# One program for latents, own queries and both attentions, with query weights loaded during the feed-forward stage

### What is the reference?

```python
def mla_project(h, pos, w_in, qg, w_uq, kvg, w_uk):
    u = h @ w_in
    cq, ckv, kr = jnp.split(u, [Q_LORA, Q_LORA + KV_LORA], axis=-1)      # 384, 256, 64
    q = (rmsnorm(cq, qg) @ w_uq).reshape(B, S, N_HEADS, QK_NOPE + QK_ROPE)   # 8 heads, 128 + 64
    q_nope, q_rope = q[..., :QK_NOPE], rope(q[..., QK_NOPE:], pos)
    c_kv = rmsnorm(ckv, kvg)
    k_rope = rope(kr, pos)
    q_lat = jnp.einsum('bshn,lhn->bshl', q_nope, w_uk)
    return q_lat, q_rope, c_kv, k_rope
def mla_attend(q_lat, q_rope, c_kv, k_rope, q_pos, k_pos):
    s = (einsum('bqhl,bkl->bhqk', q_lat, c_kv) + einsum('bqhr,bkr->bhqk', q_rope, k_rope)) * SM_SCALE
    p = jax.nn.softmax(jnp.where(mask, s, -jnp.inf), axis=-1)
    return jnp.einsum('bhqk,bkl->bqhl', p, c_kv)
# a sample group attends to 4096 paged past rows (cache_kv_latent, cache_k_rope) and its own 4
y = y + rmsnorm(mla_output(...), mix_post_gain)
f = swiglu_ffn(rmsnorm(y, ffn_pre_gain), w_gate, w_up, w_down)       # 1024 -> 2816 -> 1024
y = y + rmsnorm(f, ffn_post_gain)
```

### Which lines change?

The query program and the attention program become one block: the functions now return programs for each engine, called one after the other, with waits on single results in place of the barrier. The memory that their buffers use is laid out by hand so that attention takes over what the queries used. The rope and query weights, the page table, the swap matrix, the own cosines and sines and the key cosines are loaded in the feed-forward program, after its last down product, into memory of its hidden and down-weight buffers. In the new program the key rotations come first on TensorE, the query rope parts are added before the latent queries are kept, the sum of the rotated key moves from VectorE to GpSimd, and the gathers are as before. In the own layer the first gate and up products are made in two parts: the old residual's part, then the attention's part, accumulated in the same bank.

```diff
@@ ffn_stage: sync
-            for n in range(2, BLOCKS + QC):
+            for n in range(2, BLOCKS):
+                stream.load(sp, n)
+            sp.wait_ge(down_done, len(down_tiles))
+            sp.dma_start(k.w_pair[:], t["w_uq_rope"]).then_inc(k.w_pair_landed, 16)
+            sp.dma_start(k.pages[:], t["pages"]).then_inc(k.index_landed, 16)
+            sp.dma_start(k.offset[:], t["run_offset"]).then_inc(k.index_landed, 16)
+            sp.dma_start(k.swap[:], t["rope_swap"]).then_inc(k.swap_landed, 16)
+            sp.dma_start(k.w_uq[:], t["w_uq_nope"]).then_inc(k.w_uq_landed, 16)
+            sp.dma_start(k.own_cos[:], t["own_cos"]).then_inc(k.own_rope_landed, 16)
+            sp.dma_start(k.own_sin[:], t["own_sin"]).then_inc(k.own_rope_landed, 16)
+            sp.dma_start(k.cos[:], t["rope_cos"]).then_inc(k.cos_landed, 16)
+            for n in range(BLOCKS, BLOCKS + QC):
                 stream.load(sp, n)
@@ latents and queries: tensor
-            query_norm.sum(pe, 0)
-            for norm in key_norms:
-                norm.sum(pe, 0)
-            for n in range(HEADS // 2):
-                product(n)
-            pe.wait_ge(swap_landed, 16)
-            for g in range(GROUPS):
-
-                pe.wait_ge(key_norms[g].root_set, 1)
-                pe.matmul(rot[g][:, 0:c.widths[g]], swap[:], raw[:, c.groups[g]], start=True, stop=True).then_inc(rotated, 1)
-            for n in range(HEADS // 2, SWAPS):
-                product(n)
+        pe.wait_ge(k.swap_landed, 16)
+        for g in range(GROUPS):
+            pe.matmul(rot[g][:, 0:c.widths[g]], k.swap[:], raw[:, c.groups[g]], start=True, stop=True).then_inc(rotated, 1)
+        query_norm.sum(pe, 0)
+        pe.wait_ge(query_norm.root_set, 1)
+        for norm in key_norms:
+            norm.sum(pe, 0)
+        for n in range(SWAPS):
+            if n == RING - 1:
+                pe.wait_ge(key_norms[GROUPS - 1].root_set, 1)
+            product(n)
@@ latents and queries: sync
+        sp.dma_start(sin, t["rope_sin"]).then_inc(sin_landed, 16)
+        sp.dma_start(k.w_ukT[:], t["w_uk_turned"]).then_inc(k.w_uk_landed, 16)
...
@@ the block, one for both
+    def queries_done(eng):
+        eng.wait_ge(key_set, 1)
+        eng.wait_ge(rope_set, 3)
+        eng.wait_ge(sin_set, GROUPS)
+        eng.wait_ge(kept, len(uses))
+        for x in range(RING):
+            eng.wait_ge(*kept_by(len(items) - 1 - x))
...
+            queries.tensor(pe)
+            attention.tensor(pe)
@@ own layer: tensor
                     if f == 0 and k % (DC // 2) == 0:
+                        pe.wait_ge(operand_scaled, k // (DC // 2) + 1)
+                    elif f == 1 and k % (DC // 2) == 0:
                         pe.wait_ge(operand_set, k // (DC // 2) + 1)
-                    mm = pe.matmul(bank[f % 2][:, 0:N], w[s][:, k, j * P:(j + 1) * P], operand[:, k, :], start=(k == 0), stop=(k == DC - 1))
+                    mm = pe.matmul(bank[f % 2][:, 0:N], w[s][:, k, j * P:(j + 1) * P], (operand if f else mixed)[:, k, :],
+                                   start=(f > 0 and k == 0), stop=(k == DC - 1))
...
+            pe.wait_ge(old_gained, 1)
+            old_half("gate", w_gate, gate_bank)
+            old_half("up", w_up, up_bank).then_inc(old_read, 1)
             for f in range(FC):
@@ own layer: vector
             dve.wait_ge(mixed_set, BANKS)
-            dve.wait_ge(old_gained, 1)
             for h, part in enumerate(HALVES):
                 dve.tensor_tensor(mixed[:, part, :], mixed[:, part, :], across(part), ALU.mult).then_inc(operand_scaled, 1)
+            dve.wait_ge(old_gained, 1)
+            dve.wait_ge(old_read, 1)
+            for h, part in enumerate(HALVES):
                 dve.wait_ge(operand_scaled, h + 1)
                 dve.tensor_tensor(operand[:, part, :], operand[:, part, :], mixed[:, part, :], ALU.add).then_inc(operand_set, 1)
```

More of the change, by code:

```diff
@@ L1 @@
 from contextlib import ExitStack
+import math
 import numpy as np
@@ L1796, in attention_stage @@
-def attention_stage(nc, c, own, t, k):
+    sem = lambda n: nc.alloc_semaphore(n)
+    space = Space(flat)
+    by_cos, by_sin, sin = space.take(TOKENS), space.take(TOKENS), space.take(TOKENS)
+    q_nope, q_raw, q_by_cos, q_by_sin = (space.take(n * OWN_TOKENS).rearrange("p (h n) -> p h n", n=OWN_TOKENS)
+                                         for n in (HEADS, HEADS // 2, HEADS // 2, HEADS // 2))
+    rot, bank, ring = [banks.scores[:, g * 512:g * 512 + GW] for g in range(GROUPS)], banks.turn, [banks.scores[:, 3 * 512:4 * 512], banks.attended, banks.work]
@@ new lines, in latent_and_query_programs @@
+    totals = [bank[0][:, 0:GW], bank[1][:, 0:GW], ring[RING - 1][:, 0:GW]]
+    key_norms = [Norm(nc, ctx, c, f"keys{g}", [(g, "plain", c.acc, LC, ROW_KVN, k.latent)],
+                      (space.take(LC * GW), space.take(GW)), totals[g]) for g in range(GROUPS)]
+    query_norm = Norm(nc, ctx, own, "queries", [(0, "plain", own.acc, QC, ROW_QN, own.acc)],
+                      (space.take((QC + 1) // 2 * 2 * OWN_TOKENS), space.take(OWN_TOKENS)), total=bank[0][:, GW:GW + OWN_TOKENS])
+    rotated, key_set = sem("key_turned"), sem("key_set")
@@ new lines, in latent_and_query_programs @@
+    cos_set, sin_set = sem("key_by_cos_set"), sem("key_by_sin_set")
+    turned, kept, sin_landed = sem("latent_turned"), sem("latent_kept"), sem("key_sin_landed")
+    runs_set = sem("run_numbers_set")
+    done = sem("query_done")
+    item_kept = {"act": sem("query_kept_act"), "dve": sem("query_kept_dve")}
+    q_cos_set, zeroed, rope_set = sem("q_by_cos_set"), sem("q_rope_zeroed"), sem("q_rope_set")
+    raw = c.acc[:, LC, :]
+    uses = []
+    for i in range(0, QT, 2):
+        uses.append(([(k.latent[:, l, (i + j) * P:(i + j + 1) * P], P, (LC * j + l) * P) for j in range(2) for l in range(LC)],
+                     P, 2 * KV_LORA, k.rows[:, i:i + 2, :].rearrange("p a d -> p (a d)")))
@@ new lines, in latent_and_query_programs, with kept_by @@
+    uses.append(([(k.latent[:, l, SEQ:TOKENS], P, l * P) for l in range(LC)], SAMPLE, KV_LORA, k.new_rows[:]))
+    items = [(("rope", p), "act") for p in range(HEADS // 2)]
+    items += [(("nope", h), "act") for h in range(HEADS)]
+    items += [(("swap", p), "dve") for p in range(HEADS // 2)]
+    items += [(("latent", h), ("act", "dve")[h % 2]) for h in range(HEADS)]
+    SWAPS, LATENTS = HEADS // 2 + HEADS, HEADS + HEADS
+    def kept_by(n):
+        who = items[n][1]
+        return item_kept[who], sum(w == who for _, w in items[:n + 1])
@@ new lines, in tensor, with product @@
+    def tensor(pe):
+        def product(n):
+            (what, i), _ = items[n]
+            b = ring[n % RING]
+            if n >= RING:
+                pe.wait_ge(*kept_by(n - RING))
+            if what == "rope":
+                if i == 0:
+                    pe.wait_ge(k.w_pair_landed, 16)
+                    pe.wait_ge(query_norm.scaled, 1)
+                for x in range(QC):
+                    mm = pe.matmul(b[:, 0:OWN_TOKENS], k.w_pair[:, x, i, :], own.acc[:, x, :], start=(x == 0), stop=(x == QC - 1))
+            elif what == "nope":
+                if i == 0:
+                    pe.wait_ge(k.w_uq_landed, 16)
+                at = i * NOPE
+                for x in range(QC):
+                    mm = pe.matmul(b[:, 0:OWN_TOKENS], k.w_uq[:, x, at:at + NOPE], own.acc[:, x, :], start=(x == 0), stop=(x == QC - 1))
+            elif what == "swap":
+                pe.wait_ge(*kept_by(place(("rope", i))))
+                mm = pe.matmul(b[:, 0:OWN_TOKENS], k.swap[:], q_raw[:, i, :], start=True, stop=True)
+            else:
+                if i == 0:
+                    pe.wait_ge(k.w_uk_landed, 16)
+                pe.wait_ge(*kept_by(place(("nope", i))))
+                for l in range(LC):
+                    mm = pe.matmul(b[:, l * OWN_TOKENS:(l + 1) * OWN_TOKENS], k.w_ukT[:, i, l * P:(l + 1) * P], q_nope[:, i, :],
+                                   start=True, stop=True)
+            mm.then_inc(done, 1)
+        pe.wait_ge(k.swap_landed, 16)
[9 more added lines that the diff above has]
+            product(n)
+        for n in range(SWAPS, LATENTS):
+            product(n)
+        for n, (sources, out_rows, _, _) in enumerate(uses):
+            pe.wait_ge(key_norms[(0, 1, 2, 2, 2)[n]].scaled, 1)
+            if n >= 2:
+                pe.wait_ge(kept, n - 1)
+            for src, rows, at in sources:
+                mm = pe.transpose(bank[n % 2][0:out_rows, at:at + rows], src, c.ident[0:rows, 0:rows])
+            mm.then_inc(turned, 1)
+            for x in (2 * n, 2 * n + 1):
+                if LATENTS + x < len(items):
+                    product(LATENTS + x)
@@ new lines, in keep @@
+    def keep(eng, who, copy, a, b):
+        for n in range(a, b):
+            (what, i), keeper = items[n]
+            if keeper != who:
+                continue
+            out = ring[n % RING]
+            eng.wait_ge(done, n + 1)
+            if what == "rope":
```

(182 more changed lines are left out.)

835 lines of the change are left out of this document (314 added, 521 removed).

### What does the profiler show before the change?

One profiled execution on the slowest core, in us unless ns is written; L12 is line 12 of the kernel. 1 busy time (PEld: TensorE's weight loads), 2 busy tenths in 40 slices (PEclk: granted clock), 3 DMA queues, 4 the chain that ended last, 5 costly groups with the idle time before them and its releaser, 6 DMA issues. The chain is left out here.

```text
span 1496.8 us, 21353 instructions; the slowest of 8 cores (1480.1 to 1496.8 us)
## 1 busy us (share of the span) xinstructions
PE 1428.7 (95%) x9018; PEld 1370.2 (92%) x9018; DVE 635.4 (42%) x937; ACT 386.4 (26%) x615; POOL 403.0 (27%) x218
## 2 busy tenths in 40 slices
PE   7899999999899999999999999999999996989998
PEld 6899998899789999999999999999998875569998
DVE  6797986306663141322323141322326653313112
ACT  6344315324440212021111202021125433221001
POOL 0489943412321303031212303031241510000000
PEclk9999988789999999999999999999999998999999
DMA  7102220420211102020202112020220038118880
GB/s 204 43 28 32 65 51 13 145 80 1 71 29 43 56 30 74 26 70 16 71 29 57 44 42 71 29 71 15 70 57 15 15 118 264 65 37 301 281 297 28
DMA packets 80693, 114.37 MB, mean 76 GB/s; under 512 B 9108, under 2 KB 67352, under 8 KB 75608
## 3 DMA queue, kind: packets, MB, share of 16 engines
q1 hardware_dynamic: 80168, 107.78, 24.2%
q0 software_dynamic: 432, 5.24, 1.0%
HBM read 111.01 MB, written 1.99 MB: 75 GB/s over the span
## 5 line engine op out<-in xcount | busy, mean ns | idle before, releaser
L340 POOL TENSOR_TENSOR w_lo<-w_raw,w_hi 128x1024 fp32r<-128x1024 f32 x80 | 194.6, 2435 | 599.6 <-ACT w_hi L335 599.6
L63 PE MATMUL gate_bank<-operand_hi,w_hi 128*128 128x344 f32 (+1 forms) x560 | 180.3, 322 | 10.6 <-POOL operand_lo L267 3.7
L64 PE MATMUL gate_bank<-operand_lo,w_hi 128*128 128x344 f32 (+1 forms) x560 | 180.3, 322 | 0.0
L65 PE MATMUL gate_bank<-operand_hi,w_lo 128*128 128x344 f32 (+1 forms) x560 | 179.9, 321 | 0.0
L64 PE MATMUL up_bank<-operand_lo,w_hi 128*128 128x344 f32 (+1 forms) x536 | 171.3, 320 | 0.0
L63 PE MATMUL up_bank<-operand_hi,w_hi 128*128 128x344 f32 (+1 forms) x536 | 171.3, 320 | 0.0
L65 PE MATMUL up_bank<-operand_hi,w_lo 128*128 128x344 f32 (+1 forms) x536 | 170.9, 319 | 0.0
L1516 DVE TENSOR_TENSOR summed<-summed,down_bank 128x344 f32<-128x344 f32 (+1 forms) x224 | 114.5, 511 | 94.9 <-PE down_bank L65 94.9
L63 PE MATMUL proj<-operand_hi,w_hi 128*128 128x344 f32 (+1 forms) x432 | 144.8, 335 | 5.6 <-POOL w_lo L340 3.1
L64 PE MATMUL proj<-operand_lo,w_hi 128*128 128x344 f32 (+1 forms) x432 | 143.5, 332 | 0.0
L65 PE MATMUL proj<-operand_hi,w_lo 128*128 128x344 f32 (+1 forms) x432 | 143.4, 332 | 0.0
(11 more groups left out here) (350 smaller groups left out, 2957.8 us busy)
## 6 DMA issues: line engine op xcount, KB each, us to landing
w_raw<-in_conv_blocks SPq DMA_DIRECT2D x27, 512.0 KB, 6.1
w_raw<-in_w_ffn_gate SPq DMA_DIRECT2D x22, 512.0 KB, 4.9
w_raw<-in_w_ffn_up SPq DMA_DIRECT2D x22, 512.0 KB, 4.5
w_raw<-in_w_ffn_down SPq DMA_DIRECT2D x22, 512.0 KB, 3.6
w_gate<-in_own_gate_tiled SPq DMA_DIRECT2D x11, 1024.0 KB, 7.2
w_up<-in_own_up_tiled SPq DMA_DIRECT2D x11, 1024.0 KB, 10.5
w_down<-in_own_down_tiled SPq DMA_DIRECT2D x11, 1024.0 KB, 13.2
summed<-in_w_o_tiled SPq DMA_DIRECT2D x1, 4096.0 KB, 17.3
```

What stands on the lines that cost most here:

```text
L63: pe.matmul(out, w_hi(k), x_hi(k), start=(k == 0), stop=False)
L64: pe.matmul(out, w_hi(k), x_lo(k), start=False, stop=False)
L65: mm = pe.matmul(out, w_lo(k), x_hi(k), start=False, stop=(k == chunks - 1))
L340: pool.tensor_tensor(self.c.w_lo[s][:], self.c.raw[r][:], self.c.w_hi[s][:].bitcast(F32), ALU.subtract).then_inc(self.lo_set, 1)
```

### How long did it take before?

| what | before |
|---|---|
| time, median of 3 runs | 1490.31 us (1489.38 to 1548.01) |
| the profiled execution's own time | 1498.62 us |
| its span, slowest of 8 cores | 1496.8 us (1480.1 to 1496.8) |
| TensorE busy | 1428.7 us, 95% |
| VectorE, ScalarE, GpSimd busy | 42%, 26%, 27% |
| bytes moved | 114.37 MB, mean 76 GB/s |
| query program (1217.8 to 1251.8 us) | DMA busy 0.88 to 1.00 from 1220 to 1250 us |
| clock granted, 1240 to 1250 us | 0.66 |

### Faster or slower?

Faster: a run takes 0.92% less time than it did.

| what | before | after |
|---|---|---|
| time, median of 21 runs each | 1491.04 us | 1477.09 us |
| ratio after / before | | 0.9908, 95% interval 0.989 to 0.9926 |
| span of the profiled execution, slowest core | 1496.8 us | 1477.2 us |
| span of a core, median over all cores and runs | 1484.6 us | 1473.6 us |

The time fell by about 14 us, 0.9%.

The account below looks back on a forecast made before the run. TensorE, busy 95% of the span, was taken as the bound. Latents and queries 10.5 us, written as 10 after the gathers' limit, plus 1.2 us in the own layer: about 11 us, 1479 us, eight times in ten 1473 to 1486.

Parts of the forecast that it names:

- TensorE's 4.97 us wait for the key up-projection: Ahead of the first latent product: the wait for late-landing weights should vanish once query weights and tables load earlier, 4.97 us.
- the boundary of 4.29 us without TensorE work: Between query and attention programs: shrinks to the waits for the last copies, saving about 3.5 us.
- the gathers limit the gain: Cache gathers, leaving some 3.5 us sooner behind less traffic, allow about nine microseconds and cost at most 1 us.
- idle time costs clock, 1.5 us: Latent products after TensorE's idle: eight records took 2.10 us, later 1.07 us; perhaps 1.5 us come back.
- rotating first would be nearly neutral on TensorE, 0.5 us: Head of the query stage: rotations fill a gap, but key sums wait for the query root; 0.5 us net.
- The own layer, 1.2 us: First gate product: added half-products fill a 3.56 us gap and keep the clock; of 2.7 us about 1.2 remain.

### Why was the prediction right in size and where its reasons failed?

The forecast was 1479 us, between 1473 and 1486, and the time came to 1477.1 us. The main cause of the gain: the query program of the kernel before could not end before its gathers of the cache had landed, 35.9 to 37.5 us after its start. With 3.0 MB of query weights and tables loaded during the feed-forward program the gathers landed 29 us after it on the core of the timelines (core 4), and in the joined program nothing ahead of the cache keys waits for them. The first score product came 29.2 us after the start instead of 36.8, which is 7.6 of the 9.6 us located in the median core. With these loads put back late in the changed kernel 7.2 us were lost, part of them to its new order, which makes TensorE wait 7.67 us for the swap matrix; made two programs again it lost 1.7 us. How the 9.6 us would split with the old order is open. (The 3.4 MB of the prediction is all that stood ahead of the key up-projection; the sine table among it was not moved.)

**That TensorE's 4.97 us wait for the key up-projection was on the path: wrong.** It was the first term of the sum. Where the query work ended had no part in when the next program began: on eight cores of the kernel before it ended 28.7 to 34.9 us after the start, and the first score product followed the last gather's landing by 0.43 to 0.49 us on each. With the up-projection weights loaded sooner this wait gave way to one for the sine table, and the first score product came at 37.0 us as before (36.8); on one core the query work then ended 4.6 us later and the first score product came 1.1 us sooner, again just behind the gather. A long wait in a timeline is a cost only if nothing later closes at a fixed time. On core 0, where the wait was 2.65 us, TensorE stood 8.90 us at the boundary; on core 4, 4.97 and 4.29 us.

**That the boundary of 4.29 us without TensorE work would shrink by about 3.5 us to waits for last copies: wrong as a mechanism.** On another core it was 9.82 us in the same execution, since it lasted until the gathers had landed. With the gathers issued in the attention program instead, the boundary closed 0.32 us after the last instruction on every core. Splitting the changed kernel into two programs again cost 1.7 us in the trace from the start of the query program to the end. The two terms, 4.97 and 3.5 us, were taken for two costs and lay inside one wait for the landing; that their sum, 8.5, lies near the 7.6 us by which the first score product moved is luck. The sum also rests on a rounding: the terms add up to 10.5 us, and 1 us less for the gathers, 9.5 us, was written as 10.

**That the gathers limit the gain, and cost at most 1 us of it: nearly free as a limit, and its real part missed.** The prediction let them leave 3.5 us sooner, behind less traffic, and allow about nine microseconds. They left 3.0 us sooner after the start on core 4 and flew 17.0 instead of 20.9 us, so they landed 6.9 us sooner after the start (29.0 instead of 35.9 us); in the changed kernel only one core of eight waited for them, 0.73 us. The prediction used them only as a cap on a sum of TensorE terms; in the kernel before they were what the first score product waited for.

**That idle time costs clock, 1.5 us: right, and more than was put in.** The granted clock was 0.66 from 1240 to 1250 us before. There eight latent records took 2.10 us and the first four score records 1.20 us; after, the score records take 0.68 us, and from the first score product to the first cache keys 2.0 us pass instead of 4.0. With the changed kernel split into two programs, the cores show the link: where TensorE had stood 1.1 to 1.5 us at the boundary, 2.0 us pass there, and where it had stood 2.6 to 4.2 us, 3.1 to 4.0 us. The 1.5 us of the forecast was for the latent products alone, and those still run partly at half clock after (1.09 us for four records, 0.61 later), behind a new wait.

**That rotating first would be nearly neutral on TensorE, 0.5 us: the new schedule brought a collision that was not counted.** The short wait for the query root is there (0.54 us). But GpSimd's 128x1028 product with the cosines now starts 0.3 us after VectorE's last latent scaling; before it started 3.6 us after it (1235.72 and 1232.15 us), as GpSimd issued its gathers, and made what follows them, 3 us later. The scaling took 3.52 us for two instructions that take 1.06 us alone, and TensorE stands 3.71 us for the bank. With that product held back the scaling took 1.20 us, the first score product came 25.85 us after the start, and the stretch from start to end was 3.0 us shorter. So 3 us of possible gain were given back. By the Trainium skill, page "SBUF — State Buffer", section "Who interferes with whom", a VectorE instruction with two SBUF inputs contends with a GpSimd instruction that reads SBUF, and the order of issue decides which of the two blocks. These traces agree. Both stalled VectorE operations read twice from SBUF. The scaling began at 1221.06 us, while GpSimd was at four short products from SBUF (1219.67 to 1221.40 us), and the long product followed these without a gap: the excess of the scaling, 2.46 us, is about the long product's 2.35 us. Where the product was held back, VectorE's query rope sum began 0.02 us before it, and there GpSimd's product took 2.93 us and VectorE's second sum waited for it.

**The own layer, 1.2 us: right.** The old residual's 32 records filled the gap of 3.56 us, the first gate product took 1.96 us instead of 3.86, and the sum waited 1.36 us for the residual. From the gate product to that sum 5.13 us passed instead of 6.38 on core 4. With this part alone on the kernel before, the stretch from the own layer's first product to the sum was 0.5 to 1.6 us shorter.

**What is not located.** In the median core the traces hold 9.6 us, and over all runs the median core's span fell by 11.0 us (1484.6 to 1473.6). On the slowest core of each profiled execution the stretch fell by 11.9 us, since the kernel before spreads over 3.8 us between cores and six of the new one's eight cores lie within 0.3. What the difference of the medians, 14 us, holds beyond that has no stretch of its own, and the ratio's interval (11 to 16 us) does not ask for one.

### What carries over to other kernels?

Look at a boundary between programs on all cores: if it opens at a fixed time after the landing of GpSimd's gathers and not after the last instruction, the program is waiting for them, and no wait inside it is worth removing unless that brings the landing forward. What helped here was fewer bytes ahead of the gathers, moved into an earlier stretch, and an earlier issue. Work of GpSimd that becomes ready sooner is best placed beside VectorE instructions that don't read twice from SBUF.

### What did the runs show of the hardware that was not expected?

- With a program's GpSimd gathers in flight after its work, the next program's first product came 0.43 to 0.49 us after they had landed, on all eight cores of the kernel before, though no line of the program waits for them. A load that SyncE had issued in the same program did not hold it: it landed 0.6 to 2.4 us after that product. With no gather in flight the first product came 0.32 us after the last instruction.
- One GpSimd product of 2.35 us held back two VectorE instructions of 0.53 us each to 3.52 us in all, and, moved later, two of 0.70 us each to 3.50 us; GpSimd's own product then took 2.93 us.
- The own layer's first products had a slow stretch of clock, 3.4 us at half, on 4 of 8 cores before and 7 of 8 after, which costs those cores 1.66 us there (24.47 against 26.13 us before). It hides or doubles a gain of 1 us, so only cores with the same clock can be compared.
